# Walking the two experts of a pair together in a 16-expert mixture, on 64-column halves of the TensorE array

## The edit

Expert by expert becomes pair by pair. TensorE issues the gate products of both experts in turns, chunk by chunk, even, odd, even, odd; then the up products in the same way, then the down products. The order of the weight units in the queue goes with it: gate, gate, up, up in place of gate, up, gate, up. Both units of such a couple are waited for ahead of its first product, and counted as used after its last. The tanh and the two VectorE operations run once per pair on 128 partitions, not twice on 64. In the first pair, the gather of group 2 now stands between the gate and the up products. (The Else branch is reordered to match the units; it does not run here.)

```diff
     for j in range(n // 2):
-        order += [(what, e) for e in (2 * j, 2 * j + 1) for what in "gu"]
+        order += [(what, e) for what in "gu" for e in (2 * j, 2 * j + 1)]
         if j:
             order += [("d", 2 * j - 2), ("d", 2 * j - 1)]
...
-                    def slots_tanh(e):
-                        rows = of_pair(e)
-                        tanh(s_th[rows, e // 2 % 2, :], ring[rows, 0, 0:FF], e)
+                    def slots_tanh(j):
+                        tanh(s_th[:, j % 2, :], ring[:, 0, 0:FF], 2 * j + 1, 2)
...
-                    def hidden(e):
-
-                        rows, k = of_pair(e), e // 2 % 2
-                        dve.wait_ge(moe_tanh, l * E + (e + 1))
-                        nc.vector.scalar_tensor_tensor(s_t[rows, k, :], s_th[rows, k, :], 1.0, ring[rows, 0, 0:FF],
-                                                       ALU.add, ALU.mult).then_inc(gate_read, 1)
+                    def hidden(j):
+
+                        t = s_t[:, j % 2, :]
+                        dve.wait_ge(moe_tanh, l * E + 2 * (j + 1))
+                        nc.vector.scalar_tensor_tensor(t, s_th[:, j % 2, :], 1.0, ring[:, 0, 0:FF], ALU.add,
+                                                       ALU.mult).then_inc(gate_read, 2)
                         dve.drain()
-                        dve.wait_ge(unit_used, used(up_unit(e), l))
-                        nc.vector.scalar_tensor_tensor(s_t[rows, k, :], s_t[rows, k, :], slot_gates[rows, e:e + 1],
-                                                       ring[rows, 1, 0:FF], ALU.mult, ALU.mult).then_inc(h_ready, 1)
+                        dve.wait_ge(unit_used, used(up_unit(2 * j + 1), l))
+                        nc.vector.scalar_tensor_tensor(t, t, slot_gates[:, j:j + 1], ring[:, 1, 0:FF], ALU.mult,
+                                                       ALU.mult).then_inc(h_ready, 2)
...
-                    def project_slots(e):
-
-                        if e >= 2:
-                            pe.wait_ge(h_ready, l * E + (e - 1))
-                            pe.wait_ge(turned_moved, l * PAIRS + e // 2)
-                        rows, q = of_pair(e), e // PER_GROUP
-                        s = slice(EXPERT_SLOTS * (e % PER_GROUP), EXPERT_SLOTS * (e % PER_GROUP) + EXPERT_SLOTS)
-                        for i, u in enumerate((gate_unit(e), up_unit(e))):
+                    def pair_wait(units):
+
+                        for u in units:
                             pe.wait_ge(raw_full[SLOT[u]], landed(u, l))
-                            w = slot_view(u).rearrange("p (c n) -> p c n", c=DC)
-                            for c in range(DC):
-                                r = mm(ring[rows, i, 0:FF], slots_of(q)[:, c, s], w[:, c, :], start=c == 0,
-                                       stop=c == DC - 1)
-                            r.then_inc(unit_used, 1)
+                        return [slot_view(u) for u in units]
+
+                    def project_slots(j, b, unit):
+
+                        w = [v.rearrange("p (c n) -> p c n", c=DC) for v in pair_wait((unit(2 * j), unit(2 * j + 1)))]
+                        for c in range(DC):
+                            for i in range(2):
+                                at_slot = EXPERT_SLOTS * ((2 * j + i) % PER_GROUP)
+                                r = mm(ring[of_pair(i), b, 0:FF], slots_of(j // 2)[:, c, at_slot:at_slot + EXPERT_SLOTS],
+                                       w[i][:, c, :], start=c == 0, stop=c == DC - 1)
+                        r.then_inc(unit_used, 2)
+
+                    def gate(j):
+
+                        if j:
+                            pe.wait_ge(turned_moved, l * PAIRS + j)
+                        project_slots(j, 0, gate_unit)
+
+                    def up(j):
+
+                        if j:
+                            pe.wait_ge(h_ready, l * E + 2 * j)
+                        project_slots(j, 1, up_unit)
...
-                        for e in (2 * j, 2 * j + 1):
-                            rows, u = of_pair(e), down_unit(e)
-                            pe.wait_ge(raw_full[SLOT[u]], landed(u, l))
-                            w = slot_view(u).rearrange("p (c n) -> p c n", c=2)
-                            for a in range(2):
-                                for c in range(2):
-                                    r = mm(out_bank(j, a)[rows, :], h_t[:, j % 2, c * P:(c + 1) * P][:, rows],
-                                           w[:, c, 512 * a:512 * a + 512], start=c == 0, stop=c == 1)
-                                if e % 2 and a == 0:
-                                    r.then_inc(half_out, 1)
-                            r.then_inc(unit_used, 1)
+                        w = [v.rearrange("p (c n) -> p c n", c=2)
+                             for v in pair_wait((down_unit(2 * j), down_unit(2 * j + 1)))]
+                        for a in range(2):
+                            for c in range(2):
+                                for i in range(2):
+                                    r = mm(out_bank(j, a)[of_pair(i), :], h_t[:, j % 2, c * P:(c + 1) * P][:, of_pair(i)],
+                                           w[i][:, c, 512 * a:512 * a + 512], start=c == 0, stop=c == 1)
+                            if a == 0:
+                                r.then_inc(half_out, 1)
+                        r.then_inc(unit_used, 2)
...
-                    project_slots(0)
+                    gate(0)
                     gathered_rows(1)
                     gather(2)
-                    project_slots(1)
+                    up(0)
                     gathered_rows(2)
                     to_token_turns()
                     turn(0)
-                    project_slots(2)
-                    project_slots(3)
+                    gate(1)
+                    up(1)
...
                     for j in range(2, PAIRS):
-                        project_slots(2 * j)
-                        project_slots(2 * j + 1)
+                        gate(j)
+                        up(j)
                         scatter(j - 2)
                         turn(j)
                         down(j - 1)
```

More of the change, by code:

```diff
@@ L223, in hybrid_trunk_kernel @@
         place = sb("place", [P, T, E])
-        slot_gates = sb("slot_gates", [P, E])
+        slot_gates = sb("slot_gates", [P, PAIRS])
         fits = sb("fits", [P, 1], I32)
@@ L791, in _, with tanh @@
                                      ACT.Exp, scale=-1.0).then_inc(act_emptied, 1)
-                def tanh(dst, src, e):
+                def tanh(dst, src, e, n):
                     act.wait_ge(unit_used, used(gate_unit(e), l))
-                    nc.scalar.activation(dst, src, ACT.Tanh, scale=0.5).then_inc(moe_tanh, 1)
+                    nc.scalar.activation(dst, src, ACT.Tanh, scale=0.5).then_inc(moe_tanh, n)
                 act.wait_ge(fits_ready, l + 1)
@@ L830, in _ @@
                     gather_move(2)
-                    slots_tanh(1)
                     act.wait_ge(to_token_done, l + 1)
@@ L838, in _ @@
                     for j in range(1, PAIRS):
-                        slots_tanh(2 * j)
-                        slots_tanh(2 * j + 1)
+                        slots_tanh(j)
                         if j == 1:
@@ L854, in _ @@
                             act.wait_ge(gate_read, l * E + e)
-                        tanh(m_th, ring[:, 2 * (e % 2), :], e)
+                        tanh(m_th, ring[:, 2 * (e % 2), :], e, 1)
                     act.sem_inc(gath_act, 8)
@@ L1351, in _ @@
                     dve.wait_ge(slot_gated, l + 1)
-                    nc.vector.tensor_scalar(slot_gates[:], ring[:, 3, 0:E], 0.5, None, ALU.mult)
+                    for e in range(2):
+                        rows = of_pair(e)
+                        nc.vector.tensor_scalar(slot_gates[rows, :], ring[rows, 3, 0:E].rearrange("p (j e) -> p e j", e=2)[:, e, :],
+                                                0.5, None, ALU.mult)
                     dve.drain()
+                    gather_move(2)
                     hidden(0)
-                    gather_move(2)
-                    hidden(1)
                     for j in range(1, PAIRS):
-                        hidden(2 * j)
-                        hidden(2 * j + 1)
+                        hidden(j)
                         if j == 1:
@@ L1889, in _ @@
                     pe.wait_ge(quad_free, l * (3 * T) + 2 * T)
[L1890 to L1897, removed]
+                    for j in range(PAIRS):
+                        if j:
+                            pe.wait_ge(h_ready, l * E + 2 * j)
+                        for i in range(2):
+                            moe_in(2 * i, gate_unit(2 * j + i))
+                        for i in range(2):
+                            moe_in(2 * i + 1, up_unit(2 * j + i))
+                        if j:
+                            moe_down(2 * j - 2)
+                            moe_down(2 * j - 1)
                     moe_down(E - 2)
```

## The computation

```python
D_MODEL = 1024; SEQ = 256; DEPTH = 2
N_EXPERTS = 16; N_GROUPS = 4; TOP_K = 2; D_FF_EXPERT = 256

def grouped_moe(x, router_w, router_b, w_gate, w_up, w_down):
    bsz, s_len, d = x.shape
    xt = x.reshape(-1, d)
    gates = route_gates(xt, router_w, router_b).astype(x.dtype)   # top group, top 2 experts in it
    out = jnp.zeros_like(xt)
    for e in range(N_EXPERTS):
        h = jax.nn.silu(xt @ w_gate[e]) * (xt @ w_up[e])
        out = out + gates[:, e:e + 1] * (h @ w_down[e])
    return out.reshape(bsz, s_len, d)

def reference(...):
    for l in range(DEPTH):
        h = hybrid_mixer(x, ...)
        x = layer_norm(ALPHA * x + h, ln1_g[l], ln1_b[l])
        h = memory_cross_attention(x, mem, ...)
        x = layer_norm(ALPHA * x + h, ln2_g[l], ln2_b[l])
        h = grouped_moe(x, router_w, router_b, w_gate[l], w_up[l], w_down[l])
        x = layer_norm(ALPHA * x + h, ln3_g[l], ln3_b[l])
    return x
```

## Baseline

| | before |
| --- | --- |
| time, median of three runs | 929.92 us |
| the profiled execution, time | 929.96 us |
| its span in the profile | 928.2 us |
| PE busy | 851.0 us (92%) |
| PE weight loads busy | 668.8 us (72%) |
| DVE busy | 418.4 us (45%) |
| ACT busy | 285.1 us (31%) |
| queue of the weight loads | 162.80 MB, 49.9% of 16 engines |
| chain that ended last | PE 74%, DVE 13%, issue 4% |
| of it, L1774 (gate and up products) | 22% |
| of it, L1796 (down products) | 8% |
| granted TensorE clock, mean | 0.974 |

### Its profile

How to read it: one execution, slowest core, us unless ns; L and a number is a source line. 1 busy time by engine, 2 the same in 40 slices (tenths; PEclk the granted TensorE clock), 3 DMA queues, 4 the chain that set the end, 5 groups by cost and what they waited for, 6 DMA issues and landing times.

```text
span 928.2 us, 12403 instructions
## 1 busy us (share of the span) xinstructions
PE 851.0 (92%) x4988; PEld 668.8 (72%) x4988; DVE 418.4 (45%) x733; ACT 285.1 (31%) x496; POOL 46.1 (5%) x88
## 2 busy tenths in 40 slices
PE   4998899999979999999979889999999899999994
PEld 4977787897868565566579678777978876566652
DVE  4748855645472121111358487566355711111115
ACT  3455333454231111111143653344442311111112
POOL 4300000000050000000010000000000000000000
PEclk9999999999999999999999999999999999999997
DMA  9942145842572478886644221566417137789821
GB/s 293 345 162 91 46 136 181 267 142 90 192 254 85 165 289 339 306 339 242 214 137 136 91 91 51 171 204 214 174 52 267 51 106 257 273 339 337 320 91 47
DMA packets 62527, 176.11 MB, mean 190 GB/s; under 512 B 3856, under 2 KB 37056, under 8 KB 53248
## 3 DMA queue, kind: packets, MB, share of 16 engines
q1 hardware_dynamic: 57856, 162.80, 49.9%
q0 software_dynamic: 4032, 12.24, 4.3%
q10 hardware_dynamic: 576, 0.20, 0.1%
HBM read 174.18 MB, written 1.05 MB: 189 GB/s over the span
## 4 chain that ended last, share of the span: by engine, by line
PE 74%; DVE 13%; issue 4%; DVEq 4%; ACT 3%; DMA 1%; POOL 0%; ACTq 0%; POOLq 0%; SPq 0%
PE ring L1774 22%; PE ring L1796 8%; PE quad L1415 5%; PE quad L1416 5%; PE ring L1415 5%; PE quad L1417 5%; PE ring L1417 4%; PE ring L1416 4%; PE quad L1808 3%; DVE w_lo L871 3%; PE ring L1688 2%; PE ring L1667 1%; PE quad L1742 1%; PE quad L1743 1%; PE ring L1563 1%
## 5 line engine op out<-in xcount | busy, mean ns | idle before, releaser
L871 DVE TENSOR_TENSOR w_lo<-raw,w_hi 128x1024 fp32r<-128x1024 f32 (+1 forms) x116 | 133.4, 1191 | 91.7 <-ACT w_hi L604 88.7
L1415 PE MATMUL ring<-x_hi,w_hi 128*128 128x256 f32 x480 | 142.7, 297 | 15.7 <-DVE x_lo L890 5.5
L1416 PE MATMUL ring<-x_lo,w_hi 128*128 128x256 f32 x480 | 139.5, 291 | 0.0
L1417 PE MATMUL ring<-x_hi,w_lo 128*128 128x256 f32 x480 | 139.4, 290 | 0.0
L604 ACT CAST w_hi<-raw 128x1024 fp32r<-128x1024 f32 (+1 forms) x116 | 112.3, 1019 | 82.3 <-PE quad L1417 74.1
L1774 PE MATMUL ring<-raw,x_slots 128*64 128x256 f32 x512 | 114.5, 391 | 4.5 <-issue 4.5
L1415 PEld LDWEIGHTS ring<-x_hi,w_hi 128*128 128x128 f32 x480 | 96.1, 200 | 20.5 <-issue 10.7
L1774 PEld LDWEIGHTS ring<-raw,x_slots 128*64 128x64 f32 x512 | 69.8, 141 | 43.2 <-issue 8.9
L1416 PEld LDWEIGHTS ring<-x_lo,w_hi 128*128 128x128 f32 x480 | 96.3, 201 | 0.5 <-issue 0.5
L1417 PEld LDWEIGHTS ring<-x_hi,w_lo 128*128 128x128 f32 x480 | 95.9, 200 | 0.0
L1344 DVE TENSOR_TENSOR y_lo<-ring,y_hi 128x512 fp32r<-128x512 f32 x32 | 22.1, 692 | 98.7 <-ACT y_hi L824 98.7
(11 more groups left out here) (282 smaller groups left out, 1371.9 us busy)
## 6 DMA issues: line engine op xcount, KB each, us to landing
raw<-in_moe_w_gate SPq DMA_DIRECT2D x22, 1024.0 KB, 4.8
raw<-in_moe_w_up SPq DMA_DIRECT2D x22, 1024.0 KB, 6.0
w_raw<-in_moe_w_down SPq DMA_DIRECT2D x16, 1024.0 KB, 7.2
raw<-in_moe_w_down SPq DMA_DIRECT2D x16, 1024.0 KB, 7.2
raw<-in_w_in SPq DMA_DIRECT2D x14, 1024.0 KB, 8.9
w_raw<-in_moe_w_gate SPq DMA_DIRECT2D x10, 1024.0 KB, 5.5
w_raw<-in_moe_w_up SPq DMA_DIRECT2D x10, 1024.0 KB, 6.3
raw<-in_xattn_wk SPq DMA_DIRECT2D x8, 1024.0 KB, 6.1
```

What stands on the lines that cost most here:

```text
L871: last = nc.vector.tensor_tensor(unit_slot(u, 1, n)[:, s], raw[:, SLOT[u], s], unit_slot(u, 0, n)[:, s].bitcast(F32), ALU.subtract)
L1415: mm(out, a_hi, b_hi, start=first, stop=False)
L1416: mm(out, a_hi, b_lo, start=False, stop=False)
L1417: return mm(out, a_lo, b_hi, start=False, stop=last)
```

## A guess before measuring

TensorE was taken to bound the mixture loop, with the weight queue setting the end after the change; 42 us a layer less 5 us allowance, twice 37 us, is 74 us off, giving 856 us, range 838 to 880 us.

## Measured

New time over old: 0.896, so faster.

The kernel after takes 834.63 us (median of four runs, 833.2 to 835.69) against 931.33 us in the same comparison; the ratio is 0.896, with a 95% interval of 0.8927 to 0.8993. It is 96.7 us faster, 10.4%.

What follows compares the result with a forecast made beforehand.

Steps and rivals of the forecast that it cites:

- main step: Mixture loop: products on different column halves run side by side, so alternation takes 10.6 us a pair against 16.7 us.
- what bounds the loop: Mixture loop before: TensorE never waits, 18.98 us a pair; halving the hidden ScalarE and VectorE work gains nothing by itself.
- the pace: Mixture loop: down products and projections take 10.6 us side by side, so TensorE needs 12.9 us a pair.
- the lead-in: Start of the mixture stage: first two pairs gain about 14 us, bringing first down products from 332 to about 318 us.
- how late the weights end the stage: Mixture stage end: weight queue runs until 405 us, and the stage ends near 417 us against 459 us.
- run 83: Not a run label: the weight queue's last 30 units take 83 us without a break, from about 322 to 405 us.
- The rate: Weight queue: 381 GB/s at a share of 0.97, 2.75 us a unit, 16.5 us a pair.
- What stands behind the last unit: Mixture stage end: down products and two scatters follow the last weights at 405 us, ending near 417 us.
- The cap: Weight queue: at most 381 GB/s, so weights need 16.5 us a pair and cannot follow TensorE's 12.9 us.
- the allowance: Mixture stages: 5 us a layer taken off for couples counted as used together and TensorE's waits, with possibly low clock afterwards.
- The way to the other side: Mixture loop: alternating fp32 weight loads prevent overlap, program about 990 us; chance 0.03 of slower by over 1%.

## Afterwards

### Why the prediction missed its range, though its main step held

**The main cause.** The change gained 96.7 us (931.33 to 834.63 us) because matmuls with a 64-column stationary operand now alternate between the two column halves of the array, and the halves compute at the same time. A couple, the gate or the up products of both experts of a pair, is 16 float32 matmuls of 256 columns, 32 records in the trace. It takes 3.60 us where 32 records on one half took 7.05 us: 1.96 times the pace. A pair of experts takes 12.78 us in place of 18.98 us. With the two experts of each couple put back in series, and everything else as changed, the kernel took 903.71 us; so 69.1 us hang on the alternation itself. The other 27.6 us come almost whole from more frequent changes of halves even in series, five a pair in place of three, each worth 0.8 us: about 26 us over 16 pairs. The Trainium skill, "TensorE: Matmul & The Clock Gate", Part 3 on packing small matmuls, gives 2.38 times for three column tiles of 32; by that rule, two halves should run side by side, and the trace agrees with 1.96 times for two.

**Right: what bounds the loop.** The prediction held that TensorE never waits in the loop before and that ScalarE and VectorE are hidden. With the tanh and the two VectorE operations put back to one per expert, the kernel took 833.27 us, no different from 834.63 us.

**Right: the pace.** It read the overlap from a small product elsewhere in the kernel before that changes halves every four records (16 records in 2.00 us) beside one that does not (32 in 7.12 us), and worked out 10.6 us for down products and projections and 12.9 us a pair. Measured: 10.5 and 12.78 us. Two groups of one shape in one trace, at 0.125 and 0.22 us, were enough to see what the change would do.

**Right: the lead-in.** It put the first down products at 318 us; they start at 319.38 us.

**Wrong: how late the weights end the stage.** The prediction capped the queue at 381 GB/s, 2.75 us for a 1 MB unit, from one 4 us window of the kernel before at a DMA share of 0.97. It let the last 30 units run 83 us, from 322 to 405 us, and put 12 us of down products and scatters behind them, with the end at 417 us. The end came at 409.3 us, 7.7 us earlier. Two terms were mis-sized:

- The rate. The queue moved 417 to 419 GB/s over 57 us, 2.51 us a unit. Over all of the last 30 units, issued from 323.1 us on, it was 2.65 us a unit, as the rate was lower at both ends: 309 GB/s from 321 to 325 us, 385 GB/s from 389 to 408 us. The last unit had landed at 402.5 us and not at 405 us: 2.5 us of the 7.7 us.
- What stands behind the last unit. It was 6.8 us and not 12 us: the other 5.2 us. The last unit holds up only the last of the two down couples; the one before it started at 398.3 us, ahead of the landing. In layer 1 it was 6.8 us again (811.9 to 818.7 us).

The cap was in doubt before any run: in the kernel before, the 4 us from 365 to 369 us moved 421 GB/s at a share of 1.03. The kernel before with half of its gate and up chunks left out, every load as it was, moved 415 to 422 GB/s, so the rate was not brought by the change. The share was no safe scale either: it read 0.97 at 381 GB/s and 1.02 at 418 GB/s.

At 418 GB/s a pair's 6.3 MB need 15 us against TensorE's 12.78 us, so the queue does fall behind; but the ring holds ten units and the lead lasts almost to the end. The waits are 2.57 us in layer 0. With about 30% of the stage's bytes left out the stage from first down products to last scatter was 3.25 us shorter in layer 0 (86.66 us against 89.91 us) and 3.0 us in layer 1. So TensorE sets the pace, and the queue costs about 6 us of 834.63 us. The Trainium skill, "DMA: Bandwidth & Descriptors", Bandwidth, gives 425 GB/s for a 16 MB transfer on a single core. The trace comes near it with 418 GB/s in 1 MB transfers. The same section says that about 358 GB/s binds between HBM and SBUF, its figure for each core when both cores of a pair stream; with one core running, these loads went well above it, and the measurement decides.

**Wrong: the allowance.** 5 us a layer were taken off for couples of units counted as used together and for a low clock after waits. Neither showed: with slots freed in couples the queue ran at 417 to 419 GB/s, and the granted clock stayed at 1.00 (2.4 GHz) from 332 to 408 us, with waits of 0.5 to 1.3 us between busy stretches. The sum: the prediction had 42 us a layer before its allowance, counted from 459 us, where the last scatter of the kernel before ended at 457.9 us. The stages gained 48.6 and 46.8 us, 11.4 us more than twice 42 us; with twice 5 us of allowance that is 21.4 us, against a miss of 856 - 834.6 = 21.4 us.

**The way to the other side** was that weight loads of alternating halves prevent the overlap, for 990 us. No such thing: 64 records on alternating halves, each with its own weight load of 137 ns, pass in 6.91 us.

**Where the 48.6 us of layer 0 came from.** Up to the first down products 12.8 us (332.15 to 319.38 us); the six pairs behind them 35.0 us (113.8 us before, 78.9 us after, five periods of 12.78 us and one of 15.0 us with the waits for weights); the tail 0.9 us. At the end of layer 1's stage the lead was 95.4 us (914.1 us before, 818.7 us after), so that stage gave 46.8 us; the parts between the two stages kept their time to 0.6 us.

### What to carry to other kernels

Where stationary operands are 64 columns wide and outputs go to either half of the partitions, issue the two halves in turns, matmul by matmul: float32 products then ran at 1.96 times the pace, while turns of four matmuls cost 1.8% of the program and long runs lost most of the gain. Look for the evidence in the trace before the change: two groups of one shape with different time per record. A cap for a queue must not be read from one short window in which the queue's customers set the rate: another 4 us window of the same trace stood at 421 GB/s in place of 381. When transfers end a stage, put behind the last of them only the work that needs it, here 6.8 us and not 12 us. And a long DMA piece in the chain of waits is priced by the idle times in front of the engine's instructions: here 15 us in the chain were about 3 us in time.

### What the runs showed of the hardware that was not expected

- Records of one column half start ahead of records of the other half that were issued earlier. In the kernel before, the first projections start at 373.58 us while down products issued ahead of them start at 374.00 and 374.44 us. Each change of halves was worth 0.80 us in the kernel with couples in series and 0.81 us in the one with turns of four, 3.6 to 3.7 records of 256 columns. The timeline of PE in the kernel before, at the seam (L1796 was issued first):

```profile
373.58 0.65 PE L1774 MATMUL ring<-raw,arena 128*64 128x256 f32 x2
...
374.00 0.59 PE L1796 MATMUL ring<-raw,arena 128*64 128x512 f32 x1
...
374.06 0.59 PE L1774 MATMUL ring<-raw,arena 128*64 128x256 f32 x2
...
374.44 0.59 PE L1796 MATMUL ring<-raw,arena 128*64 128x512 f32 x1
```

- The queue of the weight loads held 415 to 422 GB/s over 57 us, with 1 MB transfers issued singly or in couples, on one core.
- The DMA share of a window can read above 1 and is not in proportion to the rate: 1.02 at 418 GB/s and 1.05 at 385 GB/s in the kernel after.
